# Gathered value pages with a larger ring, and another order at the start of the decode attention

### What does this kernel compute?

```python
def _sample_layer(x, c, ck, cv, cki, s_conv, s_ffn, page_table, lp):
    ...
    _, idx = lax.top_k(jnp.where(causal, sc, -jnp.inf), n_sel)
    ...
    phys = page_table[bidx, pidx // page]
    off = pidx % page
    ...
    k_sel = jnp.where(in_past, ck[phys, off].astype(k.dtype), k[bidx, nidx])
    v_sel = jnp.where(in_past, cv[phys, off].astype(v.dtype), v[bidx, nidx])
    o = _sparse_attend(q, k_sel, v_sel, valid)
    x1 = x + gt1 * _merge(conv_o, o, lp)
```

### Which lines change?

Value quads go by one indirect transfer each: a table `vrow` of row numbers is made near the start from the page table, and every partition of a gather fetches the 4 KB of four tokens. Twelve quads have a place: eight in `Vp`, four in `Vw`, which lies over the weight buffers `whi` and `wlo`. The load of round r (two quads) waits for the sixth-last round. `whi` gets its first output weights after the third `d_values`. At the start of the decode part, VectorE writes one mask chunk ahead of the first key copies and the other three between them; the last norm of the prompt part moves later by chunks, its squares are split, its transposes use bank 0.

```diff
             pool.wait_ge(s_used, Tally(U_OUT).index(0) + 2)
-            for q in range(DQ):
-                for part in range(4):
-                    w(pool, s_dv, 4 * (q - 1) + part + 1 if q else 0)
-                    for s in range(2):
-                        quad_of(pool, Vp[:, s, 4 * part:4 * part + 4, :].rearrange("p t d -> p (t d)"), cache_v, 2 * q + s, 4 * part,
-                                s_vp[2 * part + s])
+            tokens = cache_v[0].rearrange("n (r t) g d -> (n r) (t g d)", t=4)
+            for r in range(4 * DQ):
+                w(pool, s_dv, r - 5)
+                for s in range(2):
+                    quad = (2 * (r // 4) + s) * 4 + r % 4
+                    G.indirect_dma_start(out=v_slot(r, s), out_offset=None, in_=tokens,
+                                         in_offset=bass.IndirectOffsetOnAxis(ap=vrow[:, quad:quad + 1], axis=0))\
+                        .then_inc(v_in(r)[0], 16)
...
+        def v_slot(r, s):
+
+            r %= 6
+            return (Vp[:, s, 4 * r:4 * r + 4, :].rearrange("p t d -> p (t d)") if r < 4 else
+                    Vw[:, 2 * (r - 4) + s, :])
...
+            act.dma_start(sq[:, 0, 0:128].bitcast(I32), page_table.rearrange("b p -> (b p)").unsqueeze(0).to_broadcast([128, DB * PAGES]))\
+                .then_inc(s_pt, 16)
...
+            link(TS(vrow[:, :], rows_v, 32.0, cc("prow"), ALU.mult, ALU.add))
...
+            act.wait_ge(s_dv, 12)
             hi(Tally(U_OUT), 0, 2)
...
-                for c in range(CH):
-                    last = TS(biasD[:, c * 512:c * 512 + 512].rearrange("p (t r j) -> p j r t", t=4, j=4),
...
-                link(last)
+                link(chunk_mask(0))
...
-            for c in range(2):
-                for s in range(2):
-                    key_out(c, s)
-            o_norm(3)
+            for s in range(2):
+                key_out(0, s)
+            chunk_mask(1).then_inc(s_bias, 1)
+            for s in range(2):
+                key_out(1, s)
             for q in range(DQ):
                 for ch in range(CH):
...
+                    if q == 0 and ch < 2:
+                        chunk_mask(2 + ch).then_inc(s_bias, 1)
+                    if q == 0 and ch == 1:
+                        o_norm(3)
...
-                    if q == 0 and ch < 2:
-                        o_out(3, ch)
+                    if q == 0 and ch in (2, 3):
+                        o_out(3, ch - 2)
```

ScalarE's side of the order:

```diff
-            for c in range(2):
-                for s in range(2):
-                    key_out(c, s)
-            o_squares(3, 0)
-            o_squares(3, 1)
-            o_root(3)
-            exp_table()
+            key_out(0, 0)
+            key_out(0, 1)
+            pair_out(3)
+            for s in range(2):
+                key_out(1, s)
+                o_squares(3, 0, s)
...
+                        if q == 0 and c == 2:
+                            o_squares(3, 1, s)
+                    if q == 0 and c == 2:
+                        o_root(3)
+                        exp_table()
```

More of the change, by code:

```diff
@@ L9 @@
 I32 = mybir.dt.int32
+U32 = mybir.dt.uint32
 ACT = mybir.ActivationFunctionType
@@ L100, in const_table @@
     add("tri8", np.where(np.arange(8)[None] <= q[:, None] % 8, 0.0, OUTSIDE).astype(np.float32))
+    add("psel", (r[:, None] % 4 == np.arange(4)[None]).astype(np.float32))
+    add("prow", (r[:, None] // 4).astype(np.float32))
     cols["small"] = (0, at)
@@ L200, in layer_program @@
     with ctx:
+        WB = 16384
         def sb(name, shape, dt=F32):
@@ L206, in at @@
             with ExitStack() as inner:
-                if offset:
-                    inner.enter_context(nc.sbuf_tensor(f"below_{name}", [128, offset // 4], F32))
+                if offset + WB:
+                    inner.enter_context(nc.sbuf_tensor(f"below_{name}", [128, (offset + WB) // 4], F32))
                 return inner.enter_context(nc.sbuf_tensor(name, shape, dt))
@@ L230, in layer_program @@
         raw = sb("raw", [128, 4, 1024])
-        whi = sb("whi", [128, 2, 1024], F32R)
-        wlo = sb("wlo", [128, 2, 1024], F32R)
         rstd = sb("rstd", [128, T])
@@ L244, in layer_program @@
         ptab = sb("ptab", [1, DB * PAGES], I32)
+        vrow = sb("vrow", [128, DB * PAGES // 4], U32)
         Osb = tmp[:, :, :].rearrange("p a b -> p (a b)")[:, 0:1024]
+        whi = at(-WB, "whi", [128, 2, 1024], F32R)
+        wlo = at(-WB // 2, "wlo", [128, 2, 1024], F32R)
+        Vw = at(-WB, "Vw", [128, 4, 1024])
         TB = T * 4
@@ L278, in layer_program @@
         kTb = at(o + 8192 + TB, "kTb", [128, 4, 256])
[L279 to L283, removed]
+        rel = at(o + 25280, "rel", [128, 4, 512])
+        W8 = at(o + 16320 + TB, "W8", [128, DB, NS])
+        wN = at(o + 18368 + TB, "wN", [128, 4, 16])
+        m1 = at(o + 18624 + TB, "m1", [128, NS])
+        qiD = at(o + 18880 + TB, "qiD", [128, DB, NIH, DS])
         convT = at(o_w, "convT", [128, 8, T])
@@ L439, in layer_program @@
         s_go, s_x1o = [After(s_x[0], 16), After(s_x[1], 16)], After(s_x[2], 16)
-        s_x1i, s_fm, s_gi = [After(s_pt, 16), After(s_sn, 128)], After(s_c, 32), After(s_early, 64)
+        s_x1i, s_fm, s_gi = [After(s_pt, 32), After(s_sn, 128)], After(s_c, 32), After(s_early, 64)
         s_fi = [After(s_x[3], 16), After(s_x[4], 16), After(s_x2[0], 256), After(s_x2[1], 256), After(s_tab, 32), After(s_cst, 48), After(s_vec, 240)]
@@ L598, in quad_of, with v_in @@
                     "a (p t) g d -> p (a t g d)", t=4)).then_inc(s, 16)
+        def v_slot(r, s):
+            r %= 6
+            return (Vp[:, s, 4 * r:4 * r + 4, :].rearrange("p t d -> p (t d)") if r < 4 else
+                    Vw[:, 2 * (r - 4) + s, :])
+        def v_in(r):
+            n = r % 6
+            return s_vp[n], 64 * (3, 1)[n >= KID // 2] + 32 * (r // 6)
         def part_of(t):
@@ L717, in _ @@
             chunk(Tally(U_IDX), 16, win, C_KI, 80)
-            sp.wait_ge(s_pt, 16)
+            sp.wait_ge(s_pt, 32)
             sp.wait_ge(s_X, KT)
@@ L1008, in _ @@
             lo(Tally(U_IDX), 16, 2, 640)
-            pool.wait_ge(s_pt, 16)
+            pool.wait_ge(s_pt, 32)
             pool.wait_ge(s_X, KT)
@@ L1290, in _, with o_squares @@
             o_sq = sq[:, :, :].rearrange("p a b -> p (a b)")
-            def o_squares(blk, half):
-                if half == 0:
+            def o_squares(blk, half, part=None):
+                if half == 0 and not part:
                     act.wait_ge(s_os, blk + 1)
-                for h in range(4 * half, 4 * half + 4):
+                for h in range(4 * half, 4 * half + 4) if part is None else range(4 * half + 2 * part, 4 * half + 2 * part + 2):
                     last = A.activation(o_sq[:, h * 128:h * 128 + 128], Osb[:, h * 128:h * 128 + 128], ACT.Square,
                                         accum_out=small[:, 2, h:h + 1])
-                if half:
+                if half and part != 0:
                     last.then_inc(s_osum, 1)
@@ L1317, in _ @@
                                  accum_out=small[:, 1 + 6 * (u // 8 % 2), u % 8:u % 8 + 1]).then_inc(s_ex, 1)
-                if u >= 8 and u % 8 == 0:
+                if 8 <= u < 32 and u % 8 == 0:
                     pair_out(u // 8 - 1)
@@ L2065, in o_tr @@
                 w(pe, s_oe, 2 * blk + half)
-                pe.wait_ge(s_ade, (24, 18 + 2 * blk)[blk < 3])
+                if blk < 3:
+                    pe.wait_ge(s_ade, 18 + 2 * blk)
                 for h in range(4):
                     a = (4 * half + h) * 128
-                    ins = tr(bank(7, 128, h * 128, h * 128 + 128), Osb[:, a:a + 128], ident)
+                    ins = tr(bank(7 if blk < 3 else 0, 128, h * 128, h * 128 + 128), Osb[:, a:a + 128], ident)
                 ins.then_inc(s_ot, 1)
@@ L2076, in _ @@
                     logits(s)
-                if 0 < s < 33 and s % 8 == 0:
+                if 0 < s < 32 and s % 8 == 0:
                     if s >= 16:
@@ L2109, in d_logits @@
                 w(pe, s_dx, q)
+                if q == 0 and ch:
+                    pe.wait_ge(s_bias, 2 + ch)
                 pick = repB[:, q * 128:q * 128 + 128]
@@ L2129, in d_transpose @@
                     pe.wait_ge(s_dpe, 5 * q + part - 1)
+                elif q == 0:
+                    pe.wait_ge(s_oe, 8)
                 elif q < DQ - 1:
-                    w(pe, s_doe if part else s_dos, q)
+                    pe.wait_ge(s_doe if part else s_dos, q)
                 for k in range(4 * part, min(4 * part + 4, PAGES + 1)):
@@ L2142, in d_values @@
                         if k % 4 == 0 and k < PAGES:
-                            pe.wait_ge(s_vp[k // 2 + s], 64 * (q + (4, 2)[k // 2 + s >= KID // 2]))
+                            landed, v = v_in(4 * q + k // 4)
+                            pe.wait_ge(landed, v + 32)
                         for g in range(2):
                             a = 32 * (2 * s + g)
```

(32 more changed lines are left out.)

### Where does the old version spend its time?

The page is one execution under the profiler, slowest core; times in us unless marked ns, Lnnn a source line. Parts: engine busy times, 40 slices in busy tenths (PEclk is TensorE's granted clock), DMA queues, the critical chain, the costliest instruction groups (busy, mean ns, idle before and its releaser), DMA issues.

```text
span 2880.5 us, 51946 instructions
## 1 busy us (share of the span) xinstructions
PE 2704.4 (94%) x19853; PEld 2463.0 (86%) x19856; DVE 1965.8 (68%) x2808; ACT 1178.4 (41%) x2221; POOL 1707.1 (59%) x1974
## 2 busy tenths in 40 slices
PE   6897999999999879998999999999999989999998
PEld 2595587889964549997999999999999989999988
DVE  2426698996877643226777777777777765777796
ACT  2313323332125332225555555555555565444432
POOL 0143355444330073446787787778777777888893
PEclk8999999999999889998999999999999999999999
DMA  9722255552258583442243343433443345534535
GB/s 353 262 80 71 72 182 164 181 172 72 72 214 327 153 272 111 125 126 73 82 137 106 119 124 117 128 110 113 127 122 119 112 146 155 146 97 138 146 121 145
DMA packets 514319, 409.61 MB, mean 142 GB/s; under 512 B 31928, under 2 KB 465748, under 8 KB 513492
## 3 DMA queue, kind: packets, MB, share of 16 engines
q1 hardware_dynamic: 488002, 363.25, 41.2%
q10 hardware_dynamic: 17387, 24.05, 2.7%
q0 software_dynamic: 8704, 19.27, 2.0%
HBM read 372.70 MB, written 34.50 MB: 141 GB/s over the span
## 4 chain that ended last, share of the span: by engine, by line
PE 73%; DVE 12%; POOL 5%; issue 4%; DMA 3%; ACT 2%; SPq 0%; ACTq 0%; POOLq 0%; DVEq 0%
PE ps L2314 32%; PE ps L1639 21%; PE ps L2263 8%; POOL wlo L1052 3%; PE ps L2276 2%; DVE yb L2593 1%; DVE ye L2596 1%; DMA raw<-in_w_down 1%; PE ps L1711 1%; DVE prod L2577 1%; POOL wlo L1002 1%; DMA raw<-in_w_ada 1%; DVE scP L2490 1%; PE ps L1684 1%; PE ps L1898 1%
## 5 line engine op out<-in xcount | busy, mean ns | idle before, releaser
L1052 POOL TENSOR_TENSOR wlo<-raw,whi 128x256 fp32r<-128x256 f32 x992 | 968.1, 1006 | 280.5 <-ACT whi L1459 279.7
L1002 POOL TENSOR_TENSOR wlo<-raw,whi 128x256 fp32r<-128x256 f32 (+1 forms) x424 | 368.8, 901 | 462.2 <-ACT whi L1102 462.2
L1459 ACT ACTIVATE whi<-raw 128x512 fp32r<-128x512 f32 x620 | 386.4, 628 | 450.1 <-PE ps L2314 203.5
L1639 PE MATMUL ps<-XH,whi 128*128 128x288 f32 (+1 forms) x1760 | 388.8, 302 | 20.5 <-POOL wlo L1002 14.8
L2314 PE MATMUL ps<-XH,whi 128*128 128x288 f32 x1344 | 398.4, 296 | 6.5 <-POOL wlo L1052 6.5
L2314 PE MATMUL ps<-XL,whi 128*128 128x288 f32 x1344 | 397.9, 296 | 0.0
L2314 PE MATMUL ps<-XH,wlo 128*128 128x288 f32 x1344 | 396.6, 295 | 0.0
L2314 PE MATMUL ps<-x1R,whi 128*128 128x288 f32 x1344 | 395.9, 295 | 0.0
L1639 PE MATMUL ps<-XL,whi 128*128 128x288 f32 (+1 forms) x1760 | 378.7, 296 | 0.0
L1639 PE MATMUL ps<-XH,wlo 128*128 128x288 f32 (+1 forms) x1760 | 377.6, 295 | 0.0
L2263 PE MATMUL ps<-fH,whi 128*128 128x288 f32 x1120 | 334.8, 299 | 27.7 <-POOL wlo L1052 19.2
(11 more groups left out here) (427 smaller groups left out, 5564.3 us busy)
## 6 DMA issues: line engine op xcount, KB each, us to landing
raw<-in_w_up SPq DMA_DIRECT2D x176, 512.0 KB, 4.2
raw<-in_w_ada SPq DMA_DIRECT2D x120, 512.0 KB, 4.8
raw<-in_w_down SPq DMA_DIRECT2D x160, 256.0 KB, 3.7
raw<-in_w_in SPq DMA_DIRECT2D x68, 512.0 KB, 5.5
rawK<-in_w_ada SPq DMA_DIRECT2D x32, 512.0 KB, 7.5
Vp<-in_cache_v POOLq DMA_DIRECT2D x128, 128.0 KB, 3.9
raw<-in_w_out SPq DMA_DIRECT2D x32, 512.0 KB, 4.0
fR<-f_far ACTq DMA_DIRECT2D x28, 576.0 KB, 4.4
```

Source lines behind the costliest of these rows:

```text
L1002: last = G.tensor_tensor(l[:, a:a + width // 4], raw_of(u, m)[:, a:a + width // 4], h[:, a:a + width // 4].bitcast(F32), ALU.subtract)
L1052: last = G.tensor_tensor(lp[:, a:a + 256], src[:, a:a + 256], hp[:, a:a + 256].bitcast(F32), ALU.subtract)
L1459: A.activation(w_half(whi, i, p, h), form_of(p)[:, h * 512:h * 512 + 512], ACT.Copy).then_inc(s_hi, 1)
L1639: ins = mm(dst[:, t, :], wt, x(k0 + k, t), start=st, stop=sp_)
```

### How fast was the old version?

| what | value |
|---|---|
| time, median of 3 runs | 2874.03 us (2873.64 to 2878.46) |
| profiled execution: own time, span | 2882.38 us, 2880.5 us |
| TensorE matmul busy | 2704.4 us (94%) |
| VectorE, ScalarE, GpSimd busy | 1965.8, 1178.4, 1707.1 us |
| `Vp` loads | 128 issues of 128 KB, 3.9 us median to landing |
| granted TensorE clock, mean | 0.971 |

### What was predicted before the run?

TensorE's waits in the decode attention, at its start and for value pages, were to shrink by 26 to 28 us; 24 us were taken off 2874.03, giving 2850 us, between 2840 and 2866 in 8 cases of 10.

### Did it help?

New time over old: 0.9942, so faster.

The changed kernel takes 2859.72 us (median of four runs, 2855.95 to 2860.28) beside 2876.24 us for the kernel before (four runs): a ratio of 0.9942, 95% interval 0.9928 to 0.9956, or 16.5 us less. The profiled execution took 2859.93 us, its span is 2858.2 us.

What follows compares the result with a forecast made beforehand.

Steps and rivals of the forecast that it cites:

- Of the last 24 us the softmax and the transpositions of q = 3 keep about 10, so 14 go: End of the decode attention, TensorE away until 1076.6 us: earlier value pages for q = 3 save 14 us of the wait.
- about 4 us: Decode start: VectorE writes four mask chunks in 5.50 us before the first key copies; leaving one there saves about 4 us.
- another 3 to 5 us: Decode start: splitting ScalarE's 2.33 us of squares and moving the norm behind later chunks saves 3 to 5 us.
- In the middle about 5 go: Middle of the decode attention, TensorE away from 1004.75 to 1032.7 us: value pages of q = 1 come earlier, saving about 5 us.
- An earlier start soon waits for keys: Decode attention: SyncE issues key transfers until 1035.1 us, so not all of the 26 to 28 us can be had.
- 2 to 4 us aside: Allowance for key waits and shared DMA engines: 24 us taken off the kernel's time out of a sum of 26 to 28.
- the predicted 26 to 28 us: Sum of all savings forecast in the decode attention, at its start and in its value page waits, before the allowance for keys.
- share the DMA engines: Decode attention: gathers and key transfers use the same DMA engines, a reason given for not getting the whole 26 to 28 us.
- The way to the slower side: GpSimd's value loads: a gather holds it about 5 us a quad, kernel ends near 2890 us; slower by over 0.2%: 0.07.
- the 70 us set against it for 20 quads: GpSimd's time for the 20 quads not prefetched with the old four transfers each, against 100 us if gathers hold it longer.

### Why was the prediction right in direction and range, and its gain too large?

The main cause is the value pages of the last pair of sequences (q = 3). Before, GpSimd could load them only as the value products of the pair before (softmax weights times values) freed their places, and needed over 21 us to issue eight quads of four pages; TensorE waited for them again and again, 9.1 us in the products of q = 3. After, the stretch from the value products of q = 2 to the output projection takes 18.9 us instead of 32.7. With the gathers and the larger ring alone, and the old order at the start, the stage (first mask chunk to output projection) is 116.3 us, against 134.4 us before and 115.2 us with the whole change; with the new order alone it is 130.6 us. In time, the new order alone gave a ratio of 0.9974 (0.9962 to 0.9986; 7.5 us by the medians), the value pages alone 0.9952 (0.9935 to 0.9969; 11.7 us), both 0.9942 (0.9928 to 0.9956; 16.5 us). The times put the value pages first too, but their intervals overlap; it is the stage that separates the two.

Point by point:

- "Of the last 24 us the softmax and the transpositions of q = 3 keep about 10, so 14 go": right in size, 13.8 us went, but not only by the mechanism forecast. About 9 us are TensorE's waits for the value pages, which GpSimd's issue made. Another 4.7 us is in the products themselves, by estimate 3.8 of it TensorE's lower clock, for which the prediction had no term: the same 136 products of q = 3 took 9.13 us at a mean granted clock of 0.62 before, after the first waits at 0.50 (1.2 GHz), and 4.45 us at 1.00 (2.4 GHz) after. The two partial changes show the same: 9.51 us at 0.64 with the new order alone, 4.42 us at 1.00 with the value pages alone. That the total came out at 14 is in part luck.
- At the start, "about 4 us" for the mask and "another 3 to 5 us" for the split norm: up to the first value products 5.2 us went in this pair of traces, not 7 to 9. The size isn't settled, since six kernels with the new order show 4 to 9 us. What TensorE waits in the stage for VectorE's copies of keys went from 10.1 to 7.4 us. The forecast went wrong in keeping this gain: with the value pages settled, the order adds only 1.1 us to the stage by these traces, and TensorE then waits 6.0 us for key pages, where it waits 2.8 us with the old order.
- "In the middle about 5 go": this is the step that failed. The 4.2 us of waits for the value pages of q = 1 did go, but the two stretches between the value products of q = 0 and of q = 2 take 47.5 us after 47.8 us. Their place was taken by the wait for keys, 6.0 us in all. With the later key loads left out, these stretches took 40.2 us and the kernel 2848.64 us.
- "An earlier start soon waits for keys": right as a mechanism, but I set 2 to 4 us aside for it; of the predicted 26 to 28 us, the stage gave 19.2.
- Gathers and keys "share the DMA engines": seen. A key transfer lands after 6 us in the stretch from 995 to 1010 us beside gathers and after 2.4 us from 975 to 995. Beside it stands a cost that the prediction doesn't name, the issue itself: SyncE takes 3.16 us for a quad of four transfers and a load of page numbers, 82.2 us for the 26 quads of the stage, and still 79.8 us with half the bytes in 24 of them. With half the bytes the two middle stretches lost only 1.6 of the 7.4 us that leaving the transfers out brought, but beside gathers the halved keys still took 4.7 to 5.8 us to land, so how much of the wait is issue and how much landing is open.
- Not in the prediction at all: the four quads more that are fetched ahead fall beside the modulation weights in the prompt attention. TensorE's waits for those weights are 2.8 to 7.6 us in the five traces with this prefetch and 1.7 to 3.3 us in the three without, 5.7 and 2.6 us in the changed kernel and the one before. No run shows what that costs in time: between the two traces the stage starts 4.7 us earlier after the change, not later, and they differ by 22.3 us of span while the medians differ by 16.5. So why the stage's 19.2 us come out as 16.5 us of time stays open, within the few microseconds by which executions differ.
- The way to the slower side, a gather that holds GpSimd 5 us for a quad: it holds it 0.94 us. The 5 us had no row behind it, and the 70 us set against it for 20 quads are 54 us at the 2.7 us a quad of the kernel before. The gather lands later than the four transfers did (9.3 us against 3.9 us in the median), and with the deep ring TensorE's waits name no value transfer.

The Trainium skill says in "DMA: Bandwidth & Descriptors", section "Issuing engines are not separate DMA queues", that transfers of all issuing engines run on the same DMA engines, and that spreading them only saves the sequencer's issue time, "usually small relative to the DMA itself". The landing of 6 us beside gathers agrees with the first half. For one key transfer the second half agrees too, 0.66 us from issue to issue against 2.4 us to landing. For a stream of them it does not: with half the bytes in nearly all of them, SyncE's stream of issues still took 79.8 us instead of 82.2.

### What carries over to other kernels?

When a transfer is the last thing waited for, ask which other stream has the same length: here SyncE issued keys for 82 of the stage's 115 us, so a fix for the values could only win up to the keys' supply. Price a wait of TensorE with the clock that the products after it get: here the waits took 9.1 us, and the products among them, mostly at the lower clock, 4.7 us more than without the waits. Ring depth and a cheaper issue can stand in for each other (10.6 and 9.0 of 13.8 us, each alone); try each alone before paying for both. Look at what stands where you fetch further ahead: here the added 2 MB fell where the DMA engines already moved 400 GB/s. And repeat a stretch in several traces before a difference of 2 us in it is read as an effect: one stretch with the same code came out between 44.9 and 48.8 us.

### What was unexpected of the hardware?

An indirect gather of 128 rows of 4 KB occupied GpSimd for 0.94 us, less than two of the four direct transfers that it replaced (0.526 us each, 32 rows). A direct transfer of 64 KB on SyncE's queue costs nearly the same issue as one of 128 KB with the same rows: 26 quads in 79.8 us, of which 24 were halved, against 82.2 us.
